# Neighbourhood attention with 8x16 key tiles, values and ones as the stationary operand, and projections among the items

**Profiler page.** One profiled execution on the slowest core, in us unless ns is written; L12 is line 12 of the kernel. 1 busy time (PEld: TensorE's weight loads), 2 busy tenths in 40 slices (PEclk: granted clock), 3 DMA queues, 4 the chain that ended last, 5 costly groups with the idle time before them and its releaser, 6 DMA issues. The chain is left out here.

```text
span 6251.4 us, 98213 instructions; the slowest of 8 cores (6213.0 to 6251.4 us)
## 1 busy us (share of the span) xinstructions
PE 4882.7 (78%) x30376; PEld 2423.1 (39%) x30376; DVE 2932.1 (47%) x7204; ACT 2520.2 (40%) x6031; POOL 1276.1 (20%) x1398
## 2 busy tenths in 40 slices
PE   2999778888888657599769977888888884767994
PEld 1454344444444323244334534444444441333441
DVE  5655235444455423254656542444444443332547
ACT  2545245555555512311135442555555553223120
POOL 0000013333333311112100000333333331112120
PEclk9676887777777678799866768777777775888996
DMA  4111210000000142412121111000000004224111
GB/s 131 27 32 28 73 26 18 19 18 18 18 18 8 41 155 95 148 61 74 38 59 27 32 61 42 19 13 17 18 18 19 18 8 148 95 70 153 62 61 54
DMA packets 107146, 319.34 MB, mean 51 GB/s; under 512 B 10000, under 2 KB 62352, under 8 KB 90256
## 3 DMA queue, kind: packets, MB, share of 16 engines
q1 hardware_dynamic: 83824, 216.24, 10.4%
q0 software_dynamic: 22816, 96.81, 6.6%
HBM read 300.76 MB, written 67.11 MB: 59 GB/s over the span
## 5 line engine op out<-in xcount | busy, mean ns | idle before, releaser
L1262 POOL TENSOR_TENSOR s_MT<-s_E,s_CBT 128x512 bf16<-128x512 bf16 x512 | 604.8, 1195 | 544.3 <-ACT s_E L1107 531.7
L1107 ACT ACTIVATE s_E<-p_bk,s_bias_tok 128x128 bf16<-128x128 f32 x2048 | 572.9, 373 | 141.9 <-PE p_bk L929 115.5
L1502 PE MATMUL p_psH<-s_hT,s_w 128*128 128x512 bf16 x2048 | 474.5, 396 | 133.0 <-DVE s_w L1572 120.3
L475 ACT ACTIVATE s_PR<-p_psS 128x512 bf16<-128x512 f32 x704 | 412.9, 599 | 329.7 <-PE p_psS L438 321.2
L1250 POOL TENSOR_TENSOR s_xdec<-s_xs_bf,s_dtdec 128x256 bf16<-128x256 bf16 x480 | 306.9, 657 | 1141.1 <-ACT s_xs_bf L1032 667.2
L1518 PE MATMUL p_fpsO<-s_w,s_ffu 128*128 128x512 bf16 x2048 | 489.6, 403 | 57.0 <-DVE s_acc L1590 57.0
L875 PE MATMUL p_bk<-s_hT,s_Wg 128*128 128x512 bf16 x2048 | 486.9, 397 | 48.1 <-DMA s_Wg<-w_g 40.3
L1548 ACT ACTIVATE s_rl<-p_psH 128x512 f32<-128x512 f32 x256 | 152.6, 598 | 687.5 <-PE p_psH L1502 671.4
L1346 PE MATMUL p_mpsY<-s_yTb,s_wssd 128*128 128x512 bf16 x1024 | 245.8, 396 | 199.0 <-DMA s_yTb<-yTd 199.0
L1590 DVE TENSOR_TENSOR s_acc<-s_acc,p_fpsO 128x512 f32<-128x512 f32 x512 | 348.8, 687 | 100.8 <-PE p_fpsO L1518 94.6
L438 PE MATMUL p_psS<-s_QT,s_KT 64*128 64x256 bf16 x1408 | 387.4, 378 | 0.0
(11 more groups left out here) (187 smaller groups left out, 8269.1 us busy)
## 6 DMA issues: line engine op xcount, KB each, us to landing
s_stg<-w_ff SPq DMA_DIRECT2D x64, 1024.0 KB, 5.2
hres<-s_ln_xn POOLq DMA_DIRECT2D x48, 512.0 KB, 5.4
s_Wg<-w_g POOLq DMA_DIRECT2D x16, 1536.0 KB, 11.9
s_stg<-w_gate SPq DMA_DIRECT2D x16, 1024.0 KB, 8.5
yTd<-s_yTst SPq DMA_DIRECT2D x64, 256.0 KB, 2.1
s_stg<-w_ssd SPq DMA_DIRECT2D x16, 1024.0 KB, 8.0
s_yTb<-yTd SPq DMA_DIRECT2D x8, 2048.0 KB, 11.7
s_hin<-hres SPq DMA_DIRECT2D x32, 512.0 KB, 4.9
```

The costliest lines, as they stand in the source:

```text
L475: act.e.activation(out=PR[k % 4][:], in_=psS[k % 4][:], func=AF.Exp).then_inc(s_exp.sem, s_exp.up((l, hp, k)))
L1107: ins = act.e.activation(out=E[d_][:, cc * 128:(cc + 1) * 128], in_=bk[3 + d_][:, cc * 128:(cc + 1) * 128], func=AF.Exp, bias=s.bias_tok[: ...
L1262: pool.e.tensor_tensor(out=MT[r % 2][d_][:], in0=E[d_][:], in1=CBT[:, cb * 4:(cb + 1) * 4, :].rearrange("p a b -> p (a b)"), op=ALU.mult). ...
L1502: ins = pe.e.matmul(psH[j % 2][:], lhsT=w1[fb % 2][:, kc, fc * 128:(fc + 1) * 128], rhs=K.hT[:, kc, n * 512:(n + 1) * 512], start=kc == 0, ...
```

**Starting point.**

| what | value |
|---|---|
| time, median of 3 runs | 6260.23 us (6253.97 to 6571.17) |
| profiled execution, span of its slowest core | 6251.4 us (other cores 6213.0 to 6249.6) |
| TensorE busy, mean granted clock of that core | 4882.7 us (78%), 0.786 |
| VectorE busy | 2932.1 us (47%) |
| ScalarE busy | 2520.2 us (40%) |
| exponentials of the scores, both layers | 704, 599 ns each, 412.9 us |
| score matmuls, both layers | 1408, 64 rows by 128 keys by 256 queries |
| probabilities by V, both layers | 2816, 128x128 stationary, 65 columns |

**Reference program.**

```python
def neighbourhood_attention(q, k, v, rpb):      # S = 2048 tokens = 32 rows x 64; 16 heads x 64
    ...
    col_start = jnp.clip(cols - kc // 2, 0, GRID_W - kc)      # kc = 16
    ...
    def row_block(args):
        r, q_row = args
        r0 = jnp.clip(r - kr // 2, 0, rows - kr)              # kr = 8
        ...
        sc = jnp.einsum('bwhd,brwkhd->bhwrk', q_row, k_nb).astype(jnp.float32) + bias[None]
        p = jax.nn.softmax(sc.reshape(bsz, h, GRID_W, kr * kc), axis=-1)
        ...
        return jnp.einsum('bhwrk,brwkhd->bwhd', p, v_nb)
...
def hybrid_mixer(...):
    proj = u @ w_in                                           # q, k, v, z, xbc, dt, gate
    ya = neighbourhood_attention(q, k, v, rpb) @ w_attn_br
    ... # a bidirectional Mamba-2 branch gives ys
    merged = gates[:, :, 0] * ya + gates[:, :, 1] * ys
    return merged @ w_o
...
for l in range(2):
    mix = hybrid_mixer(h, ...)
    h = layer_norm(DN_ALPHA * h + mix, ln1_g[l], ln1_b[l])
    h = layer_norm(DN_ALPHA * h + sq_relu_mlp(h, w_ff1[l], w_ff2[l]), ln2_g[l], ln2_b[l])
```

**Change tried.** Keys are taken in tiles of 8 rows by 16 columns (4 x 4 tiles), each with the queries whose windows touch it (`RQ`, `CQ`), so a head has 16 items of 264 to 480 queries. The scores' layout (keys on partitions) stays. V beside a block of 64 ones is the stationary operand and the probabilities move, so the output arrives transposed, with its sums on the other 64 partitions, in four PSUM banks that a whole head holds. VectorE copies them to SBUF in float32; the sums go through DRAM to 128 partitions, are inverted there, come back broadcast to 64 partitions, and a multiply normalises into `aoT`. The transposes and the buffer `ao` are gone. The next pair's Q and K blocks, and half of the next group's V (four heads share a V projection), are issued among the 32 items of a pair, one matmul group at a time. V tiles need the activations in tile order, `hTp`, which VectorE copies at the start. The two phases are one; the branch and gate weights are loaded and cast by the DMA during the last heads, and the gate matmuls run one block ahead of the branch matmuls. The bias tables have 2576 columns a head instead of 1920.

```diff
+RQ = [(0, 12), (5, 20), (13, 28), (21, 32)]
+CQ = [(0, 24), (8, 40), (24, 56), (40, 64)]
+TAB_AT = [0, 23 * 24, 23 * 56, 23 * 88]
+TAB_N = 23 * 112
...
+N_ITEM = 16
+N_SLOT = 16 * N_ITEM
+LAG = 2
+KQ_ORDER = [("k", 0), ("q", 0), ("q", 1), ("k", 1), ("q", 2), ("k", 2), ("q", 3), ("k", 3)]
+
+
+def _tab_parts(ri):
+    if ri == 0:
+        return [(0, 4, 15), (4, 8, 7)]
+    if ri == 3:
+        return [(0, 7, 0), (7, 4, 19)]
+    return [(0, 15, 0)]
+
+
+def _projection_plan():
+
+
+    first = [(k, 0, n) for k, n in KQ_ORDER] + [("v", 0, n) for n in range(8)]
+    blocks, slots, done = list(first), [[] for _ in range(N_SLOT)], [[] for _ in range(N_SLOT + 1)]
+    for hp in range(8):
+        mine = []
+        if hp // 2 + 1 < 4:
+            mine += [("v", hp // 2 + 1, (hp % 2) * 4 + n) for n in range(4)]
+        if hp + 1 < 8:
+            mine += [(k, hp + 1, n) for k, n in KQ_ORDER]
+        units = [(len(blocks) + b, e) for b in range(len(mine)) for e in range(8)]
+        blocks += mine
+        for i, (p, e) in enumerate(units):
+            s = hp * 32 + i * 32 // len(units)
+            slots[s].append((p, e))
+            if e == 7:
+                done[s + 1].append(p)
+    return len(first), blocks, slots, done
+
+
+N_FIRST, BLOCKS, SLOT_UNITS, SLOT_DONE = _projection_plan()
+
...
+        OS = [K.sb(st, "OS", [128, S_TOK], F32) for _ in range(2)]
+        rb = K.sb(st, "rb", [128, S_TOK], F32)
+        rin = [K.sb(st, "rin", [128, 16], F32) for _ in range(2)]
+        rout = [K.sb(st, "rout", [128, 16], F32) for _ in range(2)]
+        with ExitStack() as sa:
+            QT = [K.sb(sa, "QT", [128, S_TOK], BF16) for _ in range(2)]
+            KT = [K.sb(sa, "KT", [128, S_TOK], BF16) for _ in range(2)]
+            Vt = [K.sb(sa, "Vt", [128, 2 * NT, 192], BF16) for _ in range(2)]
+            tab = [K.sb(sa, "tab", [128, TAB_N], BF16) for _ in range(2)]
+            PR = [K.sb(sa, "PR", [128, 480], BF16) for _ in range(3)]
+            PT = [K.sb(sa, "PT", [128, 480], BF16) for _ in range(4)]
+            wqk = [K.sb(sa, "wqk", [128, 8, 256], BF16) for _ in range(2)]
+            wv = [K.sb(sa, "wv", [128, 8, 256], BF16) for _ in range(2)]
+        with ExitStack() as sa:
+            gs = [K.sb(sa, "gs", [128, 8, 512], F32) for _ in range(2)]
+            gst = [K.sb(sa, "gyast", [128, 8, 512], BF16) for _ in range(2)]
+        psA = [K.ps(st, "psA", [128, 512], F32) for _ in range(2)]
+        psS = [K.ps(st, "psS", [128, 512], F32) for _ in range(2)]
+        psO = [K.ps(st, "psO", [128, 512], F32) for _ in range(4)]
...
+        def item(s):
+            return s // N_ITEM, (s // N_ITEM) % 2, (s % N_ITEM) // 4, s % 4
+
+        def full_banks(s):
+
+            return {7: [0], 11: [1], 15: [2, 3]}.get(s % N_ITEM, [])
...
+            def project(p, e):
+                kind, i, n = BLOCKS[p]
+                bank = psA[p % 2]
+                if e == 0:
+                    if p >= 2:
+                        taken_out(pe, p - 2)
+                    if kind == "v":
+                        pe.wait_ge(wv_d[i % 2], (l, i))
+                    else:
+                        pe.wait_ge(wqk_d[i % 2], (l, i))
+                if kind == "v":
+                    tt, k0 = e // 4, (e % 4) * 2
+                    t = 2 * n + tt
+                    pe.wait_ge(hTp_ev, (l, t // 4))
+                    for kc in (k0, k0 + 1):
+                        ins = pe.e.matmul(bank[:, tt * 256:(tt + 1) * 256], lhsT=hTp[:, kc, t * 128:(t + 1) * 128], rhs=wv[i % 2][:, kc, :], start=kc == 0, stop=kc == 7)
+                else:
+                    c0 = 0 if kind == "q" else 128
+                    ins = pe.e.matmul(bank[:], lhsT=wqk[i % 2][:, e, c0:c0 + 128], rhs=K.hT[:, e, n * 512:(n + 1) * 512],
+                                      start=e == 0, stop=e == 7)
+                if e == 7:
+                    ins.then_inc(pA.sem, pA.up((l, p)))
+
+            def scores(s):
+                h, hh, ri, ci = item(s)
+                hp = h // 2
+                for n in range(RQ[ri][0] // 8, (RQ[ri][1] - 1) // 8 + 1):
+                    pe.wait_ge(q_ev, (l, hp, n))
+                pe.wait_ge(k_ev, (l, hp, ri))
+                if s >= 2:
+                    pe.wait_ge(s_exp, (l, s - 2))
+                w = CQ[ci][1] - CQ[ci][0]
+                nq = (RQ[ri][1] - RQ[ri][0]) * w
+                rows = slice(hh * 64, hh * 64 + 64)
+                t = ri * 4 + ci
+                pe.e.matmul(psS[s % 2][:, 0:nq], lhsT=KT[hp % 2][rows, t * 128:(t + 1) * 128],
+                            rhs=QT[hp % 2][rows, :].rearrange("p (r w) -> p r w", w=64)[:, RQ[ri][0]:RQ[ri][1], CQ[ci][0]:CQ[ci][1]],
+                            start=True, stop=True).then_inc(s_ps.sem, s_ps.up((l, s)))
+
+            def outputs(s):
+                h, hh, ri, ci = item(s)
+                P = h // 4
+                t = ri * 4 + ci
+                pe.wait_ge(v_ev, (l, P, t // 2))
+                pe.wait_ge(ones_ev, l)
+                pe.wait_ge(s_p, (l, s))
+                r0, r1 = RQ[ri]
+                c0, c1 = CQ[ci]
+                w = c1 - c0
+                for q in range(r0 // 8, (r1 - 1) // 8 + 1):
+                    ra, rz = max(r0, q * 8), min(r1, q * 8 + 8)
+                    first = ci == 0 and (ri == 0 or q * 8 >= RQ[ri - 1][1])
+                    if first and h > 0:
+                        pe.wait_ge(os_ev, (l, h - 1, q))
+                    ins = pe.e.matmul(psO[q][:].rearrange("p (r w) -> p r w", w=64)[:, ra - q * 8:rz - q * 8, c0:c1],
+                                      lhsT=Vt[P % 2][:, t * 2 + (h // 2) % 2, hh * 64:hh * 64 + 128],
+                                      rhs=PT[s % 4][:, (ra - r0) * w:(rz - r0) * w], start=first,
+                                      stop=(s % N_ITEM, q) in ((7, 0), (11, 1), (15, 2), (15, 3)), skip_group_check=True)
+                ins.then_inc(pv.sem, pv.up((l, s)))
...
+            for p in range(N_FIRST):
+                for e in range(8):
+                    project(p, e)
+            for s in range(N_SLOT + LAG):
+                if s < N_SLOT:
+                    scores(s)
+                    for p, e in SLOT_UNITS[s]:
+                        project(p, e)
+                if s >= LAG:
+                    outputs(s - LAG)
...
+            for d in wga_d:
+                pe.wait_ge(d, l)
+            for c in range(8):
+                gates(0, c)
+            for d in wbr_d:
+                pe.wait_ge(d, l)
+            for n in range(4):
+                for c in range(8):
+                    k = n * 8 + c
+                    pe.wait_ge(norm, (l, 15, n))
+                    if k >= 2:
+                        pe.wait_ge(gya_ev, (l, k - 2))
+                    else:
+                        pe.wait_ge(s_exp, (l, N_SLOT - 2 + k))
+                    for kc in range(8):
+                        ins = pe.e.matmul(psS[k % 2][:], lhsT=wbr[:, kc, c * 128:(c + 1) * 128], rhs=aoT[:, kc, n * 512:(n + 1) * 512],
+                                          start=kc == 0, stop=kc == 7)
+                    ins.then_inc(y_ps.sem, y_ps.up((l, k)))
+                    if n + 1 < 4:
+                        gates(n + 1, c)
...
+            for s in range(N_SLOT):
+                h, hh, ri, ci = item(s)
+                act.wait_ge(s_ps, (l, s))
+                if s >= 3:
+                    act.wait_ge(s_p, (l, s - 3))
+                nq = (RQ[ri][1] - RQ[ri][0]) * (CQ[ci][1] - CQ[ci][0])
+                act.e.activation(out=PR[s % 3][:, 0:nq], in_=psS[s % 2][:, 0:nq], func=AF.Exp).then_inc(s_exp.sem, s_exp.up((l, s)))
+                for p in SLOT_DONE[s]:
+                    take(p)
+                if ri == 2 and h + 1 < 16:
+                    table(h + 1, ci)
...
+                for row, n, at in _tab_parts(ri):
+                    c0 = TAB_AT[ci] + at * w
+                    ins = dve.e.tensor_tensor(out=PT[s % 4][:, row * w:(row + n) * w], in0=PR[s % 3][:, row * w:(row + n) * w],
+                                              in1=tab[h % 2][:, c0:c0 + n * w], op=ALU.mult)
+                ins.then_inc(s_p.sem, s_p.up((l, s)))
...
+                    dve.e.tensor_copy(out=OS[h % 2][:, q * 512:(q + 1) * 512], in_=psO[q][:]).then_inc(os_ev.sem, os_ev.up((l, h, q)))
...
+                dve.e.tensor_tensor(out=aoT[rows, h // 2, cols], in0=OS[h % 2][rows, cols], in1=rb[rows, cols],
+                                    op=ALU.mult).then_inc(norm.sem, norm.up((l, h, q)))
+
+            for n in range(4):
+                for t in range(n * 4, n * 4 + 4):
+                    dve.wait_ge(K.ev("hT"), (h_before, t))
+                for kc in range(8):
+                    ins = dve.e.tensor_copy(out=hTp[:, kc, n * 512:(n + 1) * 512].rearrange("p (c r j) -> p r c j", c=4, r=8),
+                                            in_=K.hT[:, kc, n * 512:(n + 1) * 512].rearrange("p (r c j) -> p r c j", r=8, c=4))
+                ins.then_inc(hTp_ev.sem, hTp_ev.up((l, n)))
...
```

(211 more changed lines are left out.)

215 lines of the change are left out of this document (112 added, 103 removed).

**After the run.** The edit saved 4.9% of the run time.

| | before | after |
|---|---|---|
| lowest time | 6253.97 us | 5954.72 us |
| ratio, 95% interval | | 0.9505 (0.939 to 0.9619) |
| profiled execution, span | 6251.4 us | 6090.1 us |
| attention, layer 0 and layer 1 | 484.6, 484.7 us | 381.4, 372.1 us |
| from there to the next stage, layer 0 and 1 | 166.6, 165.1 us | 122.8, 122.2 us |

"Attention" is here the time from the first projection matmul of a layer to the start of its last value matmul; "from there to the next stage" ends at the first matmul of the SSD preparation.

A forecast was written before the change was run, and what follows sets the result against it. The prediction took TensorE as the bound in attention; 120 us a layer saved there and about 48 behind it made 168, 336 in two layers, giving 5925 us, range 5740 to 6160.

The forecast's parts named there:

- 1.25 us a slot: Attention after the change: 1.25 us for each of 224 slots, 280 us a layer.
- the step on the clock: TensorE in attention: with dense projections in nearly every slot, mostly the high clock, 2.4 GHz, was expected.
- 583 thousand columns: TensorE's columns in a layer's attention after the change: 243 us at 2.4 GHz, 486 at 1.2.
- 48 were forecast: Behind attention: transposes, staged weights and gaps go, saving about 48 us a layer.
- 345 us for attention: A layer's attention after the change: 280 us for 224 slots, 35 for the last 32, 30 for first projections.
- 35 us for the last pair: Attention's last 32 slots: 35 us a layer.
- 30 for the first projections: Start of a layer's attention: first projections take 30 us.
- 0.8 to 1.0 us a slot: ScalarE and VectorE in attention: both reach 0.8 to 1.0 us a slot with evictions, tables and normalising.
- the exponential was put at 0.48 us: ScalarE in attention: 599 ns per 256 columns becomes about 0.48 us for 371 columns.
- The way to the slower side: Attention: TensorE at 1.2 GHz plus waits, 2.2 us a slot, 550 us a layer, kernel 6330 us; chance of slower 0.05.
- the predicted sum: Attention and the output phase together: 168 us saved a layer, 336 in two layers.
- 120 us a layer: Attention: 345 us a layer after the change, 120 less than before.

**Why the prediction was right.**

The forecast was 5925 us, and the lowest time is 5954.72. The measured 5 per cent has three parts that pay, and one wait that takes back some of them; they are given per layer, two layers to the kernel.

**The main cause is that projection matmuls between the items (an item is one key block's scores, exponential, multiply and value matmuls) hold TensorE's clock at 1.00 (2.4 GHz); run by themselves, the items get 0.50 (1.2 GHz).** With the old tiles and only the projections moved among the items, attention fell from 484.6 to 388.8 us and the granted clock over it rose from 0.69 to 0.95. TensorE was busy 469 of 485 us before and 381 of 389 after, so it was in the main not idle time that was filled. With the new tiles, and the projection weights loaded early, attention took 438.0 us with the projections in a block and the clock at 0.50 over the items, against 339.8 us with them among the items. And in the kernel before the first items behind a block of projections, still at 1.00, took 0.55 us each and the later ones, at 0.50, 0.87 us. The forecast had said that dense projections in nearly every slot would mostly keep the high clock, and took 1.25 us a slot (one item and its share of projections); the step on the clock was right.

**The tiles and the swapped operands are the second part**, 46 to 51 us. The forecast counted 583 thousand columns after the change; before it were 393 thousand of projections, 180 of scores and, for the values, 1408 weight loads of 128 columns, another 180. The count ranks it rightly but is not the time: at clock 0.99, with the loads moved ahead, TensorE needed 264.2 us for about 224 items with their projections, 1.18 us a slot, where the columns alone make 0.92 by an estimate: about 1463 of projections and 742 of scores and values a slot, one a cycle at 2.4 GHz (the trace's 512-column matmuls start 0.22 us apart, which is near to that). Short matmuls cost more than their columns: in the changed kernel three value matmuls over 96 columns, starting at 232.37 us, hold up the next score matmul until 232.67, where 288 columns make 0.12 us.

**The output phase is the third**: 166.6 to 122.8 us, 44 where 48 were forecast. The transposes are gone, and the first gate matmul, at 515.3 us, does not wait for its weights.

What the forecast left out is the wait for weights. It took 345 us for attention; measured were 381.4 and 372.1, and with the loads issued earlier 339.8 and 338.7. No term of its sum stood for that wait. In the changed kernel among the items TensorE waited 41.2 us in layer 0 and 31.7 us in layer 1 for the V and the Q, K weights of the next heads, up to 15.1 us at a time. Interleaving moves the first use of the weights forward by a whole pair of heads, and the loads had not been moved with it. Without these waits the kernel is at 0.9406 of the kernel before instead of 0.9505. The forecast of 345 us is near to the kernel without waits, and there its terms miss in both directions: 1.25 us a slot (1.18), 35 us for the last pair (41, at the low clock and with waits for VectorE) and 30 for the first projections (35 up to the first value matmul).

The reason given for 1.25 us was also partly wrong. ScalarE and VectorE, expected to count with 0.8 to 1.0 us a slot, did not set it; TensorE did. In the steady stretches of the changed kernel it is busy 10.00 of 10 us; with the loads issued earlier ScalarE and VectorE were busy 162.5 and 163.6 of 264.2 us, 0.73 us a slot. The single durations were well sized: the exponential was put at 0.48 us and takes 482 ns.

The way to the slower side that the forecast named (clock stuck at 1.2 GHz and waits from the two-deep score buffers, 2.2 us a slot) needed what only the last pair shows: a clock of 0.51, but 1.28 us a slot (41 us for 32), since an item without projections is short.

The Trainium skill, "TensorE: Matmul & The Clock Gate", section "Part 1: The HAM clock gate", says that "the default state is throttled, and activity releases the throttle". The traces agree in both directions: 0.99 over the 264 us in which projections stand among the items, 0.50 in a stretch in which TensorE stood still for 15 us (250 to 260 us of the changed kernel). But if a busy TensorE in the profile is taken for activity, they differ, and the measurement decides: over the old items TensorE is busy 30.00 of 30 us (282 to 312 us of the kernel before) and the clock stays at 0.50. Why it does stays open.

By the predicted sum 336 us were to go; 299 to 310 went (lowest times 6253.97 and 5954.72; 0.9505 of 6253.97 is 5944). That it came this near is partly luck. In attention 120 us a layer were forecast and 103.2 and 112.6 measured, but without the waits for weights it is 144.8 and 146.0: the forecast put the kernel before at 465 us, about 20 too low by the stretch measured here (484.6), and the kernel after about 5 too high (345 against 339.8). These 25 us hid more than half of the 41.2 and 31.7 us of waits that it left out.

**What to carry to other kernels.**

Read the granted clock beside the busy share: here a TensorE that was busy all the time at clock 0.50 was made faster by 512-column and 128-column projection matmuls between its short ones, without taking any work away. Spreading work ahead of its old place moves the first use of its inputs as well; list the loads that feed it and move them by the same distance. To rank two parts of a rewrite, build each of them alone beside both and neither: here they added, and in attention the part that looked like mere scheduling (95 to 100 us a layer) was worth twice the one that saved work (46 to 51).
